# The start of a two-block projection kernel: feature-major input, interleaved first chunks, norm from squares of tiles

**Profile.** The page is one execution under the profiler, slowest core; times in us unless marked ns, Lnnn a source line. Parts: engine busy times, 40 slices in busy tenths (PEclk is TensorE's granted clock), DMA queues, the critical chain, the costliest instruction groups (busy, mean ns, idle before and its releaser), DMA issues. The chain is left out here.

```text
span 1646.1 us, 32613 instructions
## 1 busy us (share of the span) xinstructions
PE 1600.4 (97%) x14261; PEld 1539.4 (94%) x14261; DVE 990.7 (60%) x1320; ACT 792.4 (48%) x1128; POOL 93.1 (6%) x83
## 2 busy tenths in 40 slices
PE   8999999999998999989999999999999999999999
PEld 7989998899997899989999899999998999999999
DVE  6686547756354664485545688887557654455643
ACT  6643226333333854454443488775455334444432
POOL 2120004000000001040000000000010000000000
PEclk9999999999998999999999999999999999999999
DMA  9543323433285337548676444444654645555572
GB/s 293 187 129 104 91 91 103 154 91 91 80 226 147 93 101 257 179 101 230 188 199 182 142 142 141 142 145 144 217 157 148 206 143 165 143 165 181 169 215 90
DMA packets 80021, 253.85 MB, mean 154 GB/s; under 512 B 9153, under 2 KB 18402, under 8 KB 79624
## 3 DMA queue, kind: packets, MB, share of 16 engines
q1 hardware_dynamic: 79224, 251.57, 50.7%
q0 software_dynamic: 656, 0.21, 0.1%
HBM read 249.06 MB, written 2.69 MB: 153 GB/s over the span
## 5 line engine op out<-in xcount | busy, mean ns | idle before, releaser
L307 DVE TENSOR_TENSOR w_lo<-w_raw,w_hi 128x1024 fp32r<-128x1024 f32 (+1 forms) x452 | 549.5, 1220 | 482.5 <-ACT w_hi L302 481.9
L302 ACT ACTIVATE w_hi<-w_raw 128x1024 fp32r<-128x1024 f32 (+1 forms) x452 | 470.5, 1045 | 575.9 <-PE ps L360 460.8
L358 PE MATMUL ps<-xt,w_hi 128*128 128x256 f32 x2224 | 652.8, 294 | 11.5 <-DVE w_lo L307 7.9
L359 PE MATMUL ps<-xt,w_hi 128*128 128x256 f32 x2224 | 632.7, 284 | 0.0
L360 PE MATMUL ps<-xt,w_lo 128*128 128x256 f32 x2224 | 632.1, 284 | 0.0
L358 PEld LDWEIGHTS ps<-xt,w_hi 128*128 128x128 f32 x2224 | 429.7, 193 | 31.0 <-issue 19.5
L359 PEld LDWEIGHTS ps<-xt,w_hi 128*128 128x128 f32 x2224 | 430.2, 193 | 1.5 <-issue 1.0
L360 PEld LDWEIGHTS ps<-xt,w_lo 128*128 128x128 f32 x2224 | 429.8, 193 | 0.0
L368 PE MATMUL ps<-w_hi,xt 128*128 128x256 f32 x576 | 169.3, 294 | 0.0
L369 PE MATMUL ps<-w_lo,xt 128*128 128x256 f32 x576 | 162.8, 283 | 0.0
L370 PE MATMUL ps<-w_hi,xt 128*128 128x256 f32 x576 | 162.8, 283 | 0.0
(11 more groups left out here) (401 smaller groups left out, 1756.8 us busy)
## 6 DMA issues: line engine op xcount, KB each, us to landing
w_raw<-in_a_w_in SPq DMA_DIRECT2D x128, 512.0 KB, 3.6
w_raw<-in_w_in SPq DMA_DIRECT2D x120, 512.0 KB, 3.6
w_raw<-in_b_w_in SPq DMA_DIRECT2D x96, 512.0 KB, 3.6
w_raw<-in_w_out SPq DMA_DIRECT2D x32, 512.0 KB, 3.6
w_raw<-in_a_w_out SPq DMA_DIRECT2D x32, 512.0 KB, 3.7
w_raw<-in_b_w_out SPq DMA_DIRECT2D x32, 512.0 KB, 3.9
arena<-in_x SPq DMA_DIRECT2D x4, 512.0 KB, 6.6
w_raw<-in_w_in SPq DMA_DIRECT2D x8, 256.0 KB, 4.3
```

The costliest lines, as they stand in the source:

```text
L302: k.nc.scalar.activation(k.wh[:, p % RING, 0:m], k.raw[:, p % RAW, 0:m], ACT.Copy).then_inc(k.hi_made, 1)
L307: k.nc.vector.tensor_tensor(k.wl[:, p % RING, 0:m], k.raw[:, p % RAW, 0:m], k.wh[:, p % RING, 0:m].bitcast(F32), ALU.subtract).then_inc(k. ...
L358: pe.matmul(os, h[:, cs], xh, start=st and ct == 0, stop=False, skip_group_check=True)
L359: pe.matmul(os, h[:, cs], xl, start=False, stop=False, skip_group_check=True)
```

**Starting point.**

- time, median of 3 runs: 1650.07 us (1648.35 to 1650.73)
- profiled execution, its own time: 1647.93 us
- its span in the profile: 1646.1 us
- TensorE busy: 1600.4 us (97%)
- VectorE, ScalarE, GpSimd busy: 990.7, 792.4, 93.1 us
- granted TensorE clock, mean: 0.994
- 128x1024 weight piece: high part on ScalarE, low part on VectorE: 1045 and 1220 ns mean
- TensorE waited for VectorE's `w_lo`, whole span: 7.9 us in 8 waits
- DMA of 512 KB of x, issue to landing: 6.6 us median

**Task.**

```python
def rms_norm(x, g):
    xf = x.astype(jnp.float32)
    y = xf * lax.rsqrt(jnp.mean(xf * xf, axis=-1, keepdims=True) + NORM_EPS)
    return (y * g.astype(jnp.float32)).astype(x.dtype)
...
h = rms_norm(x, pre_norm_g)
proj = h @ w_in          # 2048 features in, split into sparse attention and RWKV inputs
...
x = x + y @ w_out        # y from both mixers; then a second block of two mixers
```

**Change tried.** The host gives x feature-major (`x_turned`) and all vectors as columns of one array. The 32 transposes of x, the transposes of the vectors and 17 of the small GpSimd DMAs go; x is split straight from SBUF. The first four chunks go through the four quarters of x together: quarter 0 of chunks 0 to 3, then quarter 1, and so on, in four PSUM banks. Squares are taken of pairs of feature tiles (eight of 128x512) and added up by GpSimd; TensorE sums over partitions. The first stage slots become 44, 58 and 94 (before 30, 33 and 38), and the first RWKV preparation starts at slot 98 (before 50).

```diff
+IN_HEAD = 4
...
-PREPARE_GAPS = ((4, 6, 12, 8, 8, 8, 4, 5, 8, 5, 5, 8, 4, 12, 5, 12, 5), (5, 6, 14, 8, 8, 2, 2, 9, 9, 5, 6, 8, 4, 12, 6, 9, 5))
+PREPARE_GAPS = ((4, 12, 12, 8, 8, 8, 4, 5, 8, 5, 5, 8, 4, 12, 5, 12, 5), (5, 6, 14, 8, 8, 2, 2, 9, 9, 5, 6, 8, 4, 12, 6, 9, 5))
...
-    at = [end(0) + 14, end(0) + 17, end(0) + 22]
+    at = [g.starts[4] + 16, g.starts[4] + 30, end(0) + 6]
...
         def pe_stages(pe):
-            pe.wait_ge(con_in, 16)
-            pe.wait_ge(dg, 1)
-            for tt in range(NT):
-                mm = pe.matmul(k.ps[:, 0, tt * P:(tt + 1) * P], one, diag[:, tt, :], start=True, stop=True)
-            mm.then_inc(bc, 1)
...
+            pe.wait_ge(idin, 16)
+            pe.wait_ge(sqa, 8)
+            norm_sums(k, pe, acc, sums_in)
             yield
...
+            else:
+                pe.wait_ge(con_in, 16)
+                pe.wait_ge(k.evac_d, k.evacs[g.c0 + IN_HEAD][1])
...
         def act_stages(act):
-            yield
+            norm_roots(k, act, means_in, ms, mst, roots_in)
             yield
...
             def _(sp):
-                sp.dma_start(pre, a["pre_norm_g"][0].rearrange("(k p) -> k p", p=P)).then_inc(gin, 16)
-                sp.dma_start(con[:, 0:2 * P], a["constants"][:, 0:2 * P]).then_inc(idin, 16)
+                sp.dma_start(k.va[:], a["vectors"][:, 0:97]).then_inc(va_in, 16)
                 for q in range(PIECES):
-                    cs = slice(q * 512, q * 512 + 512)
-                    sp.dma_start(x[:, :, cs], a["x"][0].rearrange("(t p) n -> p t n", p=P)[:, :, cs]
-                                 ).then_inc(x_in[q], 16)
-                    g.load(sp, q + 1)
-                g.load(sp, RAW)
+                    js = slice(q * KP, q * KP + KP)
+                    sp.dma_start(x[:, js, :], a["x_turned"][:, js, :]).then_inc(x_in[q], 16)
+                    g.load(sp, min(2 * q + 2, RAW))
...
             def _(pool):
...
+                for n in range(8):
+                    pool.wait_ge(sq, n + 1)
+                    if n == 0:
+                        nc.gpsimd.tensor_copy(acc, sq2[:, 0]).then_inc(sqa, 1)
+                        continue
+                    pool.wait_ge(sqa, n)
+                    nc.gpsimd.tensor_tensor(acc, acc, sq2[:, n % 2], ALU.add).then_inc(sqa, 1)
...
             def _(pe):
...
-                for kt in range(KT):
-                    if kt % KP == 0:
-                        if kt >= 2 * KP:
-                            advance(steps, KP)
-                        pe.wait_ge(x_in[kt // KP], 16)
...
-                    for tt in range(NT):
-                        mm = pe.transpose(k.ps[:, kt % 6, tt * P:(tt + 1) * P], x[:, tt, kt * P:(kt + 1) * P], ident)
-                    mm.then_inc(tp, 1)
-                merged(woven(steps, pe_stages(pe), at, 2 * KP), sparse.pe_stages(pe), late, 2 * KP)
+                merged(woven(steps, pe_stages(pe), at), sparse.pe_stages(pe), late)
...
             def _(act):
...
+                for q in range(PIECES):
+                    act.wait_ge(x_in[q], 16)
+                    for kt in range(q * KP, q * KP + KP):
+                        nc.scalar.activation(xt[:, kt, 0:S], x[:, kt, :], ACT.Copy,
+                                             scale=k.va[:, kt:kt + 1]).then_inc(hi, 1)
+                    for i in range(2 * q, min(2 * q + 2, RAW)):
+                        g.hi(act, i)
...
-                merged(woven(steps, act_stages(act), at), sparse.act_stages(act), late)
+                for n in range(8):
+                    if n >= 2:
+                        act.wait_ge(sqa, n - 1)
+                    nc.scalar.activation(sq2[:, n % 2], x[:, 2 * n:2 * n + 2, :].rearrange("p j t -> p (j t)"),
+                                         ACT.Square).then_inc(sq, 1)
+                    if n % 2:
+                        advance(steps, g.starts[n // 2 + 1] - g.starts[n // 2])
+                merged(woven(steps, act_stages(act), at, g.starts[4]), sparse.act_stages(act), late, g.starts[4])
...
-        in1 = Gemm(k, a["w_in"], first_plan(), first_places(k, tile_rooms, one_room, tok_rooms), by_kind)
+        in1 = Gemm(k, a["w_in"], first_plan(), first_places(k, tile_rooms, one_room, tok_rooms), by_kind, IN_HEAD)
```

More of the change, by code:

```diff
@@ L978, in first_layer @@
     ar = k.arena
-    x = ar[:, 0:4096].rearrange("p (t n) -> p t n", t=NT)
-    junk = ar[:, 4096:6144]
+    x = ar[:, 0:4096].rearrange("p (j t) -> p j t", t=S)
+    sq2 = ar[:, 4096:5120].rearrange("p (n t) -> p n t", n=2)
+    acc = ar[:, 5120:5632]
     oh, tn, ta = ar[0:33, 6144:6912], ar[0:33, 6912:6920], ar[0:32, 6920:6936]
-    pre, va, vb = ar[0:16, 6936:7064], ar[0:81, 7064:7192], ar[0:B_END, 7192:7320]
-    diag = ar[:, 7320:7576].rearrange("p (t f) -> p t f", t=NT)
-    st = ar[:, 7576:7582].rearrange("p (n t) -> p n t", t=NT)
+    ms, mst = ar[:, 7320:7576], ar[:, 7576:7578]
     lora = ar[:, 9216:10240]
@@ L1090, in first_layer @@
         state = sbuf(nc, ctx, "rw_state", [P, 4, 64])
-        idin, gin, con_in, x_in0, x_in1, x_in2, x_in3, neg, l_in = semaphores(
-            nc, ctx, "st", "idin gin con x0 x1 x2 x3 neg lora")
+        idin, con_in, x_in0, x_in1, x_in2, x_in3, neg, l_in = semaphores(
+            nc, ctx, "st", "idin con x0 x1 x2 x3 neg lora")
         va_in, vb_in, tab_in = k.va_in, k.vb_in, k.tab_in
-        tr, gd, tp, hi, lo, sq, ms, rt, rs, dg, bc, tr2, vec, rb, rbc = semaphores(
-            nc, ctx, "sn", "tr gd tp hi lo sq ms rt rs dg bc tr2 vec rb rbc")
+        hi, lo, sq, sqa, sums_in, means_in, roots_in, scales_in, vec, rb, rbc = semaphores(
+            nc, ctx, "sn", "hi lo sq sqa sums means roots scales vec rb rbc")
         x_in = (x_in0, x_in1, x_in2, x_in3)
         warm = ar[:, 7582:7583]
-        n_va, n_vb, n_tab = [0], [0], [0]
+        n_tab = [0]
         f1, f2, th, ug, sg, sc_, md, ce, exd, e1, kr, s2, ss, nr, rn, nb, kn, ka, bo, bp, bn, x1, tq, ev = semaphores(
@@ L1148, in pe_stages @@
             pe.wait_ge(neg, 1)
-            pe.matmul(k.ps[32:40, 3, 0:384], tn, oh[:, 0:384], start=True, stop=True)
-            pe.matmul(k.ps[0:16, 4, 0:384], ta, oh[0:32, 384:768], start=True, stop=True).then_inc(rb, 1)
+            pe.matmul(k.ps[32:40, 0, 0:384], tn, oh[:, 0:384], start=True, stop=True)
+            pe.matmul(k.ps[0:16, 1, 0:384], ta, oh[0:32, 384:768], start=True, stop=True).then_inc(rb, 1)
             yield
@@ L1355, in act_stages @@
         def act_stages(act):
+            norm_roots(k, act, means_in, ms, mst, roots_in)
             yield
             yield
-            act.wait_ge(vec, 3)
+            act.wait_ge(vec, 2)
             act.wait_ge(k.evac_d, k.evacs[g.c0 + 1][1])
@@ L1395, in act_prepare @@
             if hh == 0:
-                act.wait_ge(sq, NT)
+                act.wait_ge(sqa, 8)
             received, keys = act_shift(act, hh, 0), act_shift(act, hh, 1)
@@ L1503, in dve_stages @@
         def dve_stages(dve):
[L1504 to L1507, removed]
+            norm_means(k, dve, sums_in, ms, mst, means_in)
+            yield
+            norm_scales(k, dve, roots_in, scales_in)
+            dve.wait_ge(vb_in, 16)
             nc.vector.tensor_scalar(k.omka[:], k.va[:, A_KA:A_KA + 8], -1.0, 1.0, ALU.mult, ALU.add).then_inc(vec, 1)
             nc.vector.tensor_scalar(omu[:], k.va[:, A_MU:A_MU + 25], -1.0, 1.0, ALU.mult, ALU.add).then_inc(vec, 1)
-            yield
             dve.wait_ge(rb, 1)
-            nc.vector.tensor_copy(rows[32:40, 0:384], k.ps[32:40, 3, 0:384]).then_inc(rbc, 1)
-            nc.vector.tensor_copy(rows[0:16, 0:384], k.ps[0:16, 4, 0:384]).then_inc(rbc, 1)
+            nc.vector.tensor_copy(rows[32:40, 0:384], k.ps[32:40, 0, 0:384]).then_inc(rbc, 1)
+            nc.vector.tensor_copy(rows[0:16, 0:384], k.ps[0:16, 1, 0:384]).then_inc(rbc, 1)
             yield
@@ L1712, in _ @@
             def _(sp):
-                sp.dma_start(pre, a["pre_norm_g"][0].rearrange("(k p) -> k p", p=P)).then_inc(gin, 16)
-                sp.dma_start(con[:, 0:2 * P], a["constants"][:, 0:2 * P]).then_inc(idin, 16)
+                sp.dma_start(k.va[:], a["vectors"][:, 0:97]).then_inc(va_in, 16)
                 for q in range(PIECES):
-                    cs = slice(q * 512, q * 512 + 512)
-                    sp.dma_start(x[:, :, cs], a["x"][0].rearrange("(t p) n -> p t n", p=P)[:, :, cs]
-                                 ).then_inc(x_in[q], 16)
-                    g.load(sp, q + 1)
-                g.load(sp, RAW)
+                    js = slice(q * KP, q * KP + KP)
+                    sp.dma_start(x[:, js, :], a["x_turned"][:, js, :]).then_inc(x_in[q], 16)
+                    g.load(sp, min(2 * q + 2, RAW))
+                    if q == 1:
+                        sp.dma_start(con[:, 0:2 * P], a["constants"][:, 0:2 * P]).then_inc(idin, 16)
+                sp.dma_start(k.vb[:], a["vectors"][:, 97:97 + B_END]).then_inc(vb_in, 16)
+                g.load(sp, RAW + 4)
```

(61 more changed lines are left out.)

**Estimate beforehand.** TensorE, busy 97% of the span, was taken to set the time. Slot 40 with norm and bias work at 31.6 us against 28.8 lost 2.8 us, rounded down to 2: 1652.0 us, range 1645.0 to 1657.5.

**After the run.** Change in run time: +0.42%.

The changed kernel takes 1656.67 us, median of 5 executions (1654.10 to 1657.87), against 1650.07 us: a ratio of 1.0042 with a 95% interval of 1.003 to 1.0053, 0.4% slower. On a second chip it was 1.0052 (1.0033 to 1.0071). The profiled execution took 1657.24 us.

The account below looks back on a forecast made before the run.

Parts of the forecast that it names:

- the gain at the front: First projection, changed kernel: without transposes products start about 9 us instead of 10.3; slot 40 could begin at 24.7 us.
- the wait and its mechanism: Seventh weight piece: ScalarE splits it behind eight squares tied by two buffers to GpSimd's additions; TensorE waits 4 to 5 us.
- The counter-case: Strongest other way at slot 40: additions keep up or early pieces cover them, no wait; about 1.8 us faster, 1648.3 us.
- the piece's arrival: Seventh weight piece: eighth square ends at 27 us; high part 1.05 and low part 1.22 give 29.3 us.
- the row at 18.56 us: Timeline of the kernel before: row taken as the start of slot 16, after 16 slots sharing TensorE with 32 transposes.
- norm and bias work: Kernel before, between 25 and 30 us: about 1.9 us of TensorE time, from 17 missing products.
- slot 40 of the kernel before: First projection, kernel before: 24 slots after slot 16 take 8.3 us, norm and bias about 1.9; slot 40 at about 28.8.
- norm sums with bias products: Changed kernel, after the wait at slot 40: still to come, costing about 2.3 us.
- my sum: Start of the kernel, slot 40 with norm and bias work: 31.6 against 28.8 us, a loss of 2.8 us.
- the squeezed RWKV preparation: First RWKV preparation: squeezed into fewer slots, meets the old schedule again later; given nothing.
- a time within 0.2% of the kernel before: Whole kernel: outcome within 0.2% of the kernel before, chance 0.43.
- a slower one: Whole kernel: outcome slower by over 0.2%, chance 0.33.

**Why the prediction was right in its direction and too small in its size.**

**The main cause.** The change gives TensorE its first 40 slots (a slot is three products) early and then makes it stand still for the norm. TensorE waited 7.41 us, from 24.9 to 32.3 us, for a weight piece that ScalarE split only behind eight squares, and these were paced by GpSimd's additions, which ended at 31.2 us. With the pieces split between the squares and the norm sums moved behind that end, the kernel took 1651.25 us, 1.0005 (0.9989 to 1.0022) of the kernel before, against 1.0042 (1.003 to 1.0053) for the change as it is. With only the norm sums moved it was 1.0066, with only the pieces 1.0076, where the change itself had 1.0052 on the same chip: TensorE meets the same chain at the other place, and waited 6.99 and 6.38 us.

**Right: the gain at the front.** I expected the products, without the 32 transposes of x, to start at 9 us and 40 slots to be done at 24.7 us if nothing held them. They started at 8.43 us, and the last of the 40 slots' products started at 24.61.

**Right: the wait and its mechanism.** I expected the seventh piece to be late because it is split behind squares that wait for GpSimd's sums. The trace shows this link by link. The counter-case, that pieces made ahead would cover the additions, did not come true.

**The step that was mis-sized: the piece's arrival, 29.3 us in the sum, 32.24 us on the chip, and so a wait of 7.41 us instead of 4 to 5.** Two terms carry most of it. The last quarter of x was copied by about 19.6 us, not 18.1, as ScalarE had waited 1.92 us for the third quarter to land; this moved the whole chain by 1.5 us. And the low part took 2.26 us instead of 1.22, as it waited for GpSimd's last addition. The additions, 1.42 us from start to start and not 1.29, cost little more than the sum had, because the first of the sums is a copy of 0.84 us; with the squares at 0.57 to 0.63 us the eighth square ended at 29.0 us, not 27, and 1.5 us of these 2.0 are the late start.

**Not counted: the clock behind the wait.** After standing still TensorE ran its next fifteen products at 0.213 us from start to start instead of 0.119, about 1.4 us.

**Two more errors, of opposite sign.** I took the row at 18.56 us in the kernel before for the start of slot 16. Counted from the first product it is slot 12; slot 16 starts at 20.09 us. With 0.36 us for a slot instead of 0.34, and 3.2 us for norm and bias work instead of 1.9, slot 40 of the kernel before starts at 32.02 us, not 28.8. This makes the loss 3.2 us smaller than I reckoned. In the changed kernel norm sums with bias products took 3.6 us, not 2.3, which makes it 1.3 us larger. At the point where both kernels had done the same work the loss was 5.56 us; my sum had 2.8, rounded down to 2.

**Wrong: the squeezed RWKV preparation was given nothing.** It starts 48 slots later and has to meet the old schedule at slot 178. TensorE waited 1.3 us there for the fourth chunk's evacuation and 2.9 us for ScalarE's square; a wait of 2.3 us that the kernel before had later is gone, and 0.8 us of small ones are new. The net is about 3 us. No reason was given for putting this at nothing. That the squeeze itself causes these waits is not shown: with pieces and norm sums moved as above, and the preparation's LoRA products 4 and its sums of squares 12 slots later as well, the 2.9 us went, 5.9 us came at the next step, and the kernel took 1654.33 us instead of 1651.25.

**The sum as it was, and the luck in it.** 5.56 us at the start and about 3.3 in the preparation make the 8.9 us by which the traces differ at 131 us; medians of five executions say 6.6 us. 1656.67 us lies inside the range of 1645.0 to 1657.5, but near its end, and on a second chip the changed kernel's median was 1658.22 us, above it. I had held a time within 0.2% of the kernel before for likelier (0.43) than a slower one (0.33). That the forecast came as near as it did is partly luck: the late slot 40 of the kernel before hid 3.2 us of what the other terms lacked.

**What to carry to other kernels.**

When work leaves the busiest engine for a slower one, find every place where the busy engine meets the end of the new chain, and move all of them: here either half alone changed which place waited, and won no time. Give an in-order engine that feeds the busy one its feeding work between, not behind, steps that wait for a third engine. And when a dependent chain starts later but must end at the same point, look for the waits that this can bring, and give them a price: here about 3 us came where nothing had been counted.

**What the runs showed of the hardware.**

VectorE's low parts (two inputs in SBUF) and GpSimd's additions behaved as if they took turns by whole instructions. In the run with eight square buffers, where both ran side by side, the timeline has (read one instruction at a time):

```profile
23.91 1.29 POOL L1750 TENSOR_TENSOR arena<-arena,proj 128x512 f32<-128x512 f32 x1
24.49 1.79 DVE L307 TENSOR_TENSOR w_lo<-w_raw,w_hi 128x1024 fp32r<-128x1024 f32 x1 [4.08 <-ACT w_hi L302]
25.34 2.09 POOL L1750 TENSOR_TENSOR arena<-arena,proj 128x512 f32<-128x512 f32 x1
26.21 2.31 DVE L307 TENSOR_TENSOR w_lo<-w_raw,w_hi 128x1024 fp32r<-128x1024 f32 x1
27.58 2.06 POOL L1750 TENSOR_TENSOR arena<-arena,proj 128x512 f32<-128x512 f32 x1
```

The ends are 25.20, 26.28, 27.43, 28.52 and 29.64 us: from the second on each instruction ends 1.08 to 1.15 us after the other engine's, although it had started 0.7 to 1.2 us before that one ended. Undisturbed, a low part of 128x1024 takes 1.22 us and an addition 1.27. So four low parts, three of 128x1024 and one of 128x512, took 7.89 us instead of 3 x 1.22 + 0.69 = 4.35, and the seven additions 12.46 us instead of 9.78. In the changed kernel the last addition started first, at 29.89, and took its usual 1.27 us; the low part that started at 29.98 ended at 32.24, again 1.08 us after it. The Trainium skill, page "SBUF — State Buffer", section "SBUF: two separate sides", says that a VectorE `tensor_tensor` with both inputs in SBUF contends with GpSimd's reads, the loser being blocked for the whole instruction. The traces agree, with the ends above.

TensorE's clock stayed at its lower level for a varying time once it had stood still for 5 to 9 us. It was granted at 0.50 until about 36.4 us in the changed kernel (restart at 32.3) and until 38.6 in a second execution of it (32.8), until 40.0 with eight buffers (33.65), until 40.8 with the pieces split alone (33.6), and until 44.8, 12 us after the restart, with the norm sums moved alone (32.8).
